# Loading the up halves of a mixture-of-experts layer from ScalarE's DMA queue

### What does this kernel compute?

```python
def first_block(...):
    h = rmsnorm(x, norm1_g)
    x = x + hybrid_mixer(h, w_in, ..., w_out)
    h = rmsnorm(x, norm2_g)
    x = x + moe_ffn(h, w_router, b_router, w_gate, b_gate, w_up, b_up, w_down, b_down)
    return rmsnorm(x, normf_g)

# in moe_ffn, for each expert e and the tokens xb routed to it
# (w_gate, w_up, w_down: 32 experts x 1024 x 1024, f32):
gate = xb @ w_gate[e] + b_gate[e]
up = xb @ w_up[e] + b_up[e]
gate = jnp.minimum(gate, 7.0)
up = jnp.clip(up, -7.0, 7.0)
glu = gate * jax.nn.sigmoid(1.702 * gate)
y = (glu * (up + 1.0)) @ w_down[e] + b_down[e]     # weighted by the token's gate, summed

def second_block(...):   # afterwards, on the result of the first
    ...                  # mixes fox_attention and gated_delta_rule, then a gated feed-forward layer
```

### What was edited?

SyncE leaves out the pieces whose number within their expert is 2 or 3, the up halves. ScalarE issues both up halves of the next expert, on its own queue, right behind the sigmoid of this one; it has by then waited until the gate bank was read, and needs no other wait. Its loop now goes by rounds of four experts, as SyncE's does. Slots, semaphores of landing, sizes and all waits of the other engines stay.

```diff
             load_biases(sp, A, brows[1], sem, 1, 1)
+            mine = [n for n in range(8, 32) if n % Pieces.PER not in (2, 3)]
             with sp.Fori(0, last) as rnd:
-                for n in range(8, 32):
+                for n in mine:
                     load_next(n, rnd)
-            for n in range(8, 24):
-                load_next(n, last)
+            for n in mine:
+                if n < 24:
+                    load_next(n, last)
...
             rows_kept(0)
-            with act.Fori(0, steps) as i:
+            last = act.value_load(passes[0:1, 1:2], min_val=NE // Pieces.ROUND - 1,
+                                  max_val=S // CAP * (NE // Pieces.ROUND) - 1)
+
+            def expert(i, n):
+
                 bank_moved(act, GATE, i)
                 act.activation(sg[:, :], gt[:, :], ACT.Sigmoid, scale=1.702).then_inc(sem("sig"), 1)
+                nxt = act.snap(i + 1)
+                if n is not None:
+                    e = act.snap(nxt % NE)
+                    for h in range(2):
+                        pieces.load(act, A, n + h, e)
 
                 act.wait_ge(sem("scattered"), i + 1)
...
+            with act.Fori(0, last) as rnd:
+                for r in range(Pieces.ROUND):
+                    expert(act.snap(Pieces.ROUND * rnd + r), Pieces.PER * r + 8)
+            for r in range(Pieces.ROUND):
+                expert(act.snap(Pieces.ROUND * last + r), Pieces.PER * r + 8 if r < Pieces.ROUND - 1 else None)
```

More of the change, by code:

```diff
@@ L1237, in _ @@
                 bank_free(act.copy(gpickT[:, :, :], bank[:, 0:NT * P].rearrange("p (t n) -> p t n", t=NT)), T)
-                nxt = act.snap(i + 1)
                 bank_done(act, G_, nxt)
```

### What does the profiler show before the change?

How to read it: one execution, slowest core, us unless ns; L and a number is a source line. 1 busy time by engine, 2 the same in 40 slices (tenths; PEclk the granted TensorE clock), 3 DMA queues, 4 the chain that set the end, 5 groups by cost and what they waited for, 6 DMA issues and landing times. The chain is left out here.

```text
span 1765.1 us, 23244 instructions
## 1 busy us (share of the span) xinstructions
PE 1698.9 (96%) x9346; PEld 983.7 (56%) x9346; DVE 608.8 (34%) x1103; ACT 439.4 (25%) x630; POOL 291.8 (17%) x184
## 2 busy tenths in 40 slices
PE   9998999999999999999999999899999989989998
PEld 7653333333333333232323233898998889989986
DVE  4234121112112121111212123853564433468862
ACT  2111111111111111010101112553365234444443
POOL 1200000000000000000000001436144314434653
PEclk9999999999999999999999999899999999999999
DMA  9444999999999999999999995233143025545452
GB/s 352 160 173 189 413 430 427 428 428 428 428 428 428 428 427 428 428 428 428 428 428 428 428 427 201 97 142 104 41 152 135 1 96 172 181 137 179 156 191 96
DMA packets 91621, 507.39 MB, mean 287 GB/s; under 512 B 7963, under 2 KB 31560, under 8 KB 66984
## 3 DMA queue, kind: packets, MB, share of 16 engines
q1 hardware_dynamic: 91416, 506.00, 70.9%
q10 hardware_dynamic: 144, 0.52, 0.1%
HBM read 505.46 MB, written 1.05 MB: 287 GB/s over the span
## 5 line engine op out<-in xcount | busy, mean ns | idle before, releaser
L1300 PE MATMUL ps<-ring,xg 128*64 128x512 f32 x1536 | 342.1, 598 | 16.0 <-DMA ring<-in_w_up 16.0
L184 POOL TENSOR_TENSOR low<-ring,high 128x1024 fp32r<-128x1024 f32 x81 | 206.4, 2554 | 298.9 <-ACT high L181 252.0
L1300 PEld LDWEIGHTS ps<-ring,xg 128*64 128x64 f32 x1536 | 106.3, 137 | 249.1 <-issue 211.5
L1411 PE MATMUL ps<-hTh,high 128*128 128x256 f32 x800 | 231.6, 289 | 9.0 <-POOL low L184 8.5
L1412 PE MATMUL ps<-hTl,high 128*128 128x256 f32 x800 | 229.3, 287 | 0.0
L1413 PE MATMUL ps<-hTh,low 128*128 128x256 f32 x800 | 229.1, 286 | 0.0
L181 ACT CAST high<-ring 128x1024 fp32r<-128x1024 f32 x162 | 168.8, 1047 | 213.3 <-PE ps L1413 145.6
L1332 PE MATMUL ps<-ring,aT 128*64 128x512 f32 x768 | 175.4, 598 | 0.0
L1694 POOL MEMSET eps<- 128x1 f32 x1 | 0.1, 98 | 1005.0 <-POOLq L1103 1005.0
L184 DVE TENSOR_TENSOR low<-ring,high 128x1024 fp32r<-128x1024 f32 x81 | 105.2, 1301 | 170.6 <-ACT high L181 170.2
L1411 PEld LDWEIGHTS ps<-hTh,high 128*128 128x128 f32 x800 | 156.7, 196 | 12.7 <-POOL low L184 10.3
(11 more groups left out here) (409 smaller groups left out, 2295.0 us busy)
## 6 DMA issues: line engine op xcount, KB each, us to landing
ring<-in_w_down SPq DMA_DIRECT2D x53, 2048.0 KB, 32.4
ring<-in_w_gate SPq DMA_DIRECT2D x48, 2048.0 KB, 30.6
ring<-in_w_up SPq DMA_DIRECT2D x48, 2048.0 KB, 32.7
ring<-in_w_in SPq DMA_DIRECT2D x23, 2048.0 KB, 8.6
extra<-in_w_gate SPq DMA_DIRECT2D x16, 2048.0 KB, 29.2
extra<-in_w_up SPq DMA_DIRECT2D x16, 2048.0 KB, 32.1
extra<-in_w_down SPq DMA_DIRECT2D x16, 2048.0 KB, 35.7
ring<-in_w_up SPq DMA_DIRECT2D x22, 1024.0 KB, 7.1
```

The costliest lines, as they stand in the source:

```text
L184: eng.tensor_tensor(lo, self.raw(u), hi.bitcast(F32), ALU.subtract).then_inc(self.sem(who + "_split"), 1)
L1300: last = pe.matmul(bank[h * CAP:(h + 1) * CAP, :], xg[:, c, kh, :], w[:, c, h * 512:(h + 1) * 512], start=False, stop=kh == 1 and c == 3)
L1411: pe.matmul(out, wh, xh, start=start, stop=False)
```

### What were the times without the change?

| | before |
|---|---|
| median of 3 runs | 1765.45 us (1765.38 to 1769.03) |
| profiled execution, its own time | 1766.8 us |
| its span in the trace | 1765.1 us |
| TensorE busy (PE) | 1698.9 us, 96% |
| ScalarE busy (ACT) | 439.4 us, 25% |
| VectorE busy (DVE) | 608.8 us, 34% |
| queue q1 (SyncE's loads) | 506.00 MB |
| queue q10 | 0.52 MB |
| the ring's up pieces | 48 loads of 2048 KB, 32.7 us from issue to landing |
| the ring's down pieces | 53 loads of 2048 KB, 32.4 us |

### What did the forecast say?

The prediction took the DMA engines, full at 428 GB/s, to bound the expert stage. It summed 1765.4 + 6.9 (lag at the stage's end) + 4.6 (later start) = 1777 us, between 1764 and 1787.

### Did it help?

Run time went up by 0.58%.

Over 14 runs each the kernel before took 1769.47 us in the median (1763.43 to 1778.66) and the changed kernel 1780.36 us (1772.74 to 1788.37). The ratio is 1.0058, with a 95% interval of 1.0042 to 1.0075: 0.58% slower, 10.3 us of 1769.5.

The account below looks back on a forecast made before the run.

Parts of the forecast that it names:

- the order of service: End of the expert stage: TensorE, held by the second gate half, ends 14.1 us behind the last landing, not 7.2; 6.9 us more.
- a late start: Stage start: first up loads wait for the sigmoid's end (507.1 instead of 502.5), leaving the engines idle some 4.6 us longer.
- one number beside the sum: Expert stage: the period per expert stays 29.4 us, since the total DMA rate stays.
- the strongest way to a faster kernel: Expert stage: fuller engines, 1% more rate, save 0.3 us per expert, without lags 1757 us; faster by over 0.2%: chance 0.10.
- Nothing given back: After the stage: none of the added time is returned, since TensorE bounds the second block.
- the same reckoning: Stage end: TensorE's time from the awaited piece to its expert's end, less loads still to come: 23.9 against 9.8, 14.1 behind.

### Why was the prediction right?

The prediction was 1777 us, 11.6 us over the kernel before, from the order of service (6.9) and a late start (4.6). Measured were 0.58%, 10.3 us, and 9.4 us in the trace of the stage. The direction, the mechanism and the first term held; the second term, the start, was sized too large, and one number beside the sum was off. The main cause of the loss is that the up halves, in a queue of their own, overtake the gate halves that TensorE needs first: this alone cost 6.6 us of the stage's 9.4, and about the rest came from the later issue of the up halves at the start.

- **The main cause.** It was predicted that the two queues would share the rate, so that the up halves come long before their use and the gate halves late. They did: with loads in both queues, from 520 to 530 us, SyncE's moved 2.18 MB and ScalarE's 2.15. The up halves landed 15.6 us after issue instead of 32.7, the gate halves after 33.9 instead of 30.6, and TensorE's waits went from the up halves to the gate halves. With the up halves on ScalarE's queue but issued as early as before, the stage took 939.1 us against 932.5: the second queue alone costs 6.6 us, for the predicted 6.9. The Trainium skill says, in "DMA: Bandwidth & Descriptors", section "Queues, rings and completion order", that each DMA engine goes round-robin between the queue rows that have work, a packet at a time; the trace agrees, with its 2.18 and 2.15 MB.
- **No gain in rate.** It was given as the strongest way to a faster kernel that two queues might keep the engines fuller. The rate from 300 to 600 us was 428 GB/s before and after. The Trainium skill says in "DMA: Bandwidth & Descriptors", section "Issuing engines are not separate DMA queues", that starting transfers from several engines saves only the sequencer's time; the trace agrees, with 428 GB/s in both kernels.
- **The price is lag, not rate.** It was predicted that the time per expert stays, and that TensorE ends 14.1 us behind the landing of the last load instead of 7.2. It ended 14.6 us behind instead of 7.9, and the time per expert is 29.9 us in both kernels once loads bound it. The waits on loads began at 421 us instead of 595. That fits an estimate: a free TensorE needs 28.26 us for an expert and the loads 29.86, so it gains 1.6 us on them with each, and 9.4 us less of a head start is used up 5.9 experts sooner, as it was. A third split made the mechanism firm: with the down halves in the second queue instead, no load is left to come behind the awaited one, the same reckoning forecast a lag of 17.0 us, and it was 17.8, with the stage 9.4 us longer and no issue late.
- **The late start, sized too large.** It was predicted that the first up loads, held until the sigmoid, leave the engines idle 4.6 us longer. With one queue and only that delay the stage took 935.9 us, 3.4 us more. The first up load was even 4.8 us later there, so about 1.4 us were made up. The traces show room for that: before the change the engines did not stay full after this early load either (0.96 of their time and 375 GB/s from 180 to 190 us, against 0.99 and 426 after). The term of the sum that was off is this one, 4.6 for 3.4.
- **The time per expert.** Both kernels were given 29.4 us, bytes over mean rate; both took 29.9, and only once TensorE had used up its head start. The prediction had TensorE waiting about once per expert; its products waited 17 times in the kernel before, all from 595 us on. Both cancelled in the difference.
- **Nothing given back.** It was predicted that the second block returns none of it. Its own time differs in the profiled runs by more than the effect (the mean granted clock was 0.985 and 0.977), so these two traces don't settle this. But over all runs the change cost 10.3 us, with 7.4 to 13.3 as its interval, and 9.7 us when runs are compared at equal clock, for 9.4 us of the stage: that leaves no room for much.

The kernel with the gate halves in the second queue, up and down halves left with SyncE, fits less well. The same reckoning forecast no loss; its stage took 3.6 us more, TensorE's waits for up halves began at 516 us instead of 595, and of the loss 1.8 us is left over all its runs at equal clock. It does show that a second queue costs by which loads it carries and not as such: for the same bytes the up halves cost 6.6 us and the down halves 9.4. Where its own 3.6 us come from stays open.

### What carries over to other kernels?

When the DMA engines are full and one queue holds the loads in the order of their use, expect a second queue to add no rate (428 GB/s here with one and with two) and to let some loads overtake others that are needed sooner; buffers then hold data that waits. Which loads go apart decides the price: in the stage it was 3.6 us for the gate halves, 6.6 for the up halves and 9.4 for the down halves. The cost does not show in the rate: look at which load TensorE waits for, at the time from issue to landing by tensor, and at how far the last product trails the last load. Holding a load back was cheap here while the queue was full (3.4 us for the whole stage, with the rate at 428 GB/s again from 220 us on), so first ask which of the two, the issue time or the queue, a change really moves.

### What did the runs show of the hardware?

The DMA engines do not finish together. Between the point at which they run dry and the landing of the stage's last load lie 7.9 us before the change (1074.6 and 1082.5 us) and 7.7 after (1080.4 and 1088.1). The same shows behind the first two loads of the second block, which follow: in the kernel after, the windows from 1090 to 1096 us read a share of 0.07 and 26 GB/s, a sixteenth of 428, as with one engine still at work while the others are idle:

```profile
1088.00:1090.00 2.00, 2.00 (x12) 0.69 (x8) 1.19 (x2) 0.00 (x0) 0.00 (x0) 1.00 0.74 281
1090.00:1092.00 2.00, 2.00 (x14) 0.98 (x12) 1.13 (x2) 0.37 (x1) 0.00 (x0) 1.00 0.07 26
```

A load counts as landed only some 8 us after most engines are through with it, so an engine that trails may be what sets the 29.9 us per expert where the mean rate gives 12.58 MB / 428 GB/s = 29.4; that is an inference, not tested. Why one engine trails was not tried.
